# Weight pieces stored one after the other, X loaded in the weights' queue, and the first FFN weights held until a transfer has landed

**Trace summary.** How to read it: one execution, slowest core, us unless ns; L and a number is a source line. 1 busy time by engine, 2 the same in 40 slices (tenths; PEclk the granted TensorE clock), 3 DMA queues, 4 the chain that set the end, 5 groups by cost and what they waited for, 6 DMA issues and landing times.

```text
span 1971.4 us, 27871 instructions; the slowest of 8 cores (1948.6 to 1971.4 us)
## 1 busy us (share of the span) xinstructions
PE 1683.1 (85%) x10184; PEld 816.5 (41%) x10184; DVE 985.4 (50%) x1615; ACT 589.7 (30%) x834; POOL 83.7 (4%) x112
## 2 busy tenths in 40 slices
PE   1487875959799999998888888987789999999986
PEld 0134533523344444443344443443334444444443
DVE  1346672683543446435555655564635433453457
ACT  1334562673511101113323342424442111111143
POOL 1000010000000000000000000000000000000000
PEclk8698987988899999999988999999989999999998
DMA  9964599015451315440337662347240302241013
GB/s 165 148 173 91 78 157 217 28 49 162 65 71 23 54 27 78 64 76 5 43 86 131 128 150 65 128 86 171 86 86 1 65 1 33 36 75 20 1 50 123
DMA packets 108202, 162.39 MB, mean 82 GB/s; under 512 B 3328, under 2 KB 82944, under 8 KB 103298
## 3 DMA queue, kind: packets, MB, share of 16 engines
q0 software_dynamic: 79696, 104.48, 31.7%
q1 hardware_dynamic: 28372, 56.12, 9.3%
HBM read 214.07 MB, written 27.72 MB: 123 GB/s over the span
## 4 chain that ended last, share of the span: by engine, by line
PE 66%; DMA 10%; DVE 10%; ACT 8%; issue 5%; DVEq 0%; ACTq 0%; POOL 0%; SPq 0%; POOLq 0%
PE PS L443 62%; PE PS L452 4%; DMA Wada<-w_ada 3%; DMA Wpw<-w_pw 2%; DMA scr_b<-BBR 1%; ACT L464 1%; DMA scr_z<-ZT 1%; ACT HF L464 1%; DVE X L480 1%; DVE gTM L480 1%; DVE ST L1429 1%; DVE gRS L486 1%; ACT HB L464 1%; DMA Wgo<-scr_wo 1%; DVE fRS L486 1%
## 5 line engine op out<-in xcount | busy, mean ns | idle before, releaser
L443 PE MATMUL PS<-HF,Wg 128*128 128x512 bf16 x1408 | 340.3, 385 | 32.4 <-ACT HF L464 31.4
L443 PE MATMUL PS<-HF,Wu 128*128 128x512 bf16 x1408 | 335.2, 381 | 0.0
L443 PE MATMUL PS<-HID,Wd 128*128 128x512 bf16 (+1 forms) x1440 | 319.5, 379 | 15.8 <-DVE HID L468 14.4
L468 DVE TENSOR_TENSOR HID<-SGT,PS 128x512 bf16<-128x512 f32 x176 | 120.7, 687 | 407.2 <-PE PS L443 381.9
L480 DVE SCALAR_TENSOR_TENSOR X<-PS,MOD,X 128x512 f32<-128x512 f32 (+1 forms) x392 | 262.7, 733 | 104.0 <-PE PS L443 103.9
L464 ACT ACTIVATE SGT<-PS 128x512 f32<-128x512 f32 x176 | 104.7, 596 | 693.1 <-PE PS L443 629.6
L443 PEld LDWEIGHTS PS<-HF,Wg 128*128 128x128 bf16 x1408 | 138.2, 99 | 201.0 <-issue 42.6
L443 PEld LDWEIGHTS PS<-HID,Wd 128*128 128x128 bf16 x1440 | 140.9, 99 | 183.5 <-issue 28.9
L443 PEld LDWEIGHTS PS<-HF,Wu 128*128 128x128 bf16 x1408 | 138.5, 98 | 169.5 <-issue 7.1
L443 PE MATMUL PS<-HB,Wpw 128*128 128x512 bf16 x512 | 122.6, 400 | 36.9 <-DMA Wpw<-w_pw 23.7
L443 PE MATMUL PS<-Wv,H 128*128 128x512 bf16 x512 | 125.1, 389 | 17.7 <-DVE MOD L468 11.5
(11 more groups left out here) (181 smaller groups left out, 1434.7 us busy)
## 6 DMA issues: line engine op xcount, KB each, us to landing
Wada<-w_ada POOLq DMA_DIRECT2D x24, 1024.0 KB, 12.1
Wgu<-scr_wu POOLq DMA_DIRECT2D x12, 1024.0 KB, 5.3
Wgo<-scr_wo POOLq DMA_DIRECT2D x12, 1024.0 KB, 5.2
X<-xp SPq DMA_DIRECT2D x10, 1024.0 KB, 20.1
Wg<-w_gate POOLq DMA_DIRECT2D x10, 1024.0 KB, 12.1
Wu<-w_up POOLq DMA_DIRECT2D x10, 1024.0 KB, 14.6
Wd<-w_down POOLq DMA_DIRECT2D x10, 1024.0 KB, 11.4
Wpw<-w_pw POOLq DMA_DIRECT2D x6, 1024.0 KB, 23.4
```

Of the source, the lines that this page charges most:

```text
L443: ins = pe.matmul(out, lhsT=l, rhs=r, start=(first and i == 0), stop=(last and i == n - 1))
L468: return S.comp('dve', lambda v, o=out, a=in0, b=in1, op=op: v.tensor_tensor(out=o, in0=a, in1=b, op=op), reads, writes)
```

**Starting point.**

- median of 3 runs: 1973.54 us (1970.57 to 1976.2)
- the profiled execution's own time: 1972.97 us
- its span, slowest core: 1971.4 us (cores 1948.6 to 1971.4)
- TensorE busy: 1683.1 us, 85%
- VectorE, ScalarE busy: 985.4 us, 589.7 us
- GpSimd's DMA queue (q0): 79696 packets, 104.48 MB, 31.7% of 16 engines' span
- SyncE's DMA queue (q1): 28372 packets, 56.12 MB, 9.3%
- one modulation piece (Wada), issue to landing: 12.1 us median, 1024 KB
- chain that ended last, by engine: PE 66%, DMA 10%, DVE 10%, ACT 8%, issue 5%

**Computes.**

```python
def conv_module(h, ctx, w_pw1, b_pw1, w_dw, b_dw, ln_g, ln_b, w_pw2, b_pw2):
    a = h @ w_pw1 + b_pw1                                   # (B, T, 2D)
    z = a[..., :D_MODEL] * jax.nn.sigmoid(a[..., D_MODEL:])  # GLU -> (B, T, D)
    full = jnp.concatenate([ctx.astype(z.dtype), z], axis=1)  # (B, CTX+T, D)
    y = lax.conv_general_dilated(
        full, w_dw[:, None, :].astype(full.dtype), window_strides=(1,), padding='VALID',
        dimension_numbers=('NWC', 'WIO', 'NWC'), feature_group_count=D_MODEL) + b_dw
    y = jax.nn.silu(layernorm(y, ln_g, ln_b))
    out = y @ w_pw2 + b_pw2
    return out, full[:, -CONV_CTX:, :]

def swiglu(h, w_gate, w_up, w_down):
    return (jax.nn.silu(h @ w_gate) * (h @ w_up)) @ w_down

cs = jax.nn.silu(c)
for i in range(DEPTH):
    mod = cs @ w_ada[i] + b_ada[i]                       # (B, 6D)
    sh1, sc1, g1, sh2, sc2, g2 = jnp.split(mod, 6, axis=-1)
    h = modulate(rmsnorm(x, norm_mix_g[i]), sh1, sc1)
    ...                                                  # conv_module (i = 0), gmlp_module (i = 1)
    x = x + g1[:, None, :] * out
    h = modulate(rmsnorm(x, norm_ffn_g[i]), sh2, sc2)
    x = x + g2[:, None, :] * swiglu(h, ffn_w_gate[i], ffn_w_up[i], ffn_w_down[i])
```

**Change tried.** Every weight tensor is laid out on the host so that one piece is a dense block, with all values of a partition one after the other in DRAM (before, a partition's part of most pieces was 8 rows of 512 f32 in different places). X and the output are stored tile by tile. The loads of X move from SyncE's queue to GpSimd's: tile 0 ahead of the first weight pieces, tile 1 behind the six pieces that fill the arena, tiles 2 and 3 behind the four modulation products, with the convolution's constants after them. The piece ('g', 0, 0), and with it all that follows in the queue, waits until both parts of BBC of the first half have landed.

```diff
+UNIT_CHUNKS = (4, 4, 4, 2, 4, 4)
...
-    xp_d = din("xp", [128, KC, SEQ])
+    xp_d = din("xp", [NTI, 128, KC, NT])
...
-    w_ada_d = din("w_ada", [2, D, 6 * D])
-    w_pw1_d = din("w_pw1", [D, 2 * D])
-    w_pw2_d = din("w_pw2", [D, D])
-    w_in_d = din("w_in", [D, 2 * E])
-    w_out_d = din("w_out", [E, D])
-    w_gate_d = din("w_gate", [2, D, FF])
-    w_up_d = din("w_up", [2, D, FF])
-    w_down_d = din("w_down", [2, FF, D])
-
-    yp_d = dout("yp", [128, KC, SEQ])
+    w_ada_d = din("w_ada", [2, 6, 2, 128, KC * 512])
+    w_pw1_d = din("w_pw1", [4, 128, KC * 512])
+    w_pw2_d = din("w_pw2", [2, 128, KC * 512])
+    w_v_d = din("w_v", [4, 128, 2 * E])
+    w_u_d = din("w_u", [4, 128, KC * 512])
+    w_out_d = din("w_out", [4, 128, EC * 256])
+    w_gate_d = [din("w_gate%d" % u, [2, 128, KC * n * 128]) for u, n in enumerate(UNIT_CHUNKS)]
+    w_up_d = [din("w_up%d" % u, [2, 128, KC * n * 128]) for u, n in enumerate(UNIT_CHUNKS)]
+    w_down_d = [din("w_down%d" % u, [2, 128, n * D]) for u, n in enumerate(UNIT_CHUNKS)]
+
+    yp_d = dout("yp", [NTI, 128, KC, NT])
...
-            return wrows(w_ada_d[l], 0, KC, j * D + h * 512, 512), KC, 512
-        if k == 'pw1':
-            return wrows(w_pw1_d, 0, KC, key[1] * 512, 512), KC, 512
-        if k == 'pw2':
-            return wrows(w_pw2_d, 0, KC, key[1] * 512, 512), KC, 512
+            return w_ada_d[l, j, h], KC, 512
+        if k in ('pw1', 'pw2'):
+            return (w_pw1_d if k == 'pw1' else w_pw2_d)[key[1]], KC, 512
         if k in ('g', 'u'):
             _, l, u = key
-            f0, n = FUNITS[u]
-            return wrows((w_gate_d if k == 'g' else w_up_d)[l], 0, KC, f0 * 128, n * 128), KC, n * 128
+            return (w_gate_d if k == 'g' else w_up_d)[u][l], KC, FUNITS[u][1] * 128
         if k == 'd':
             _, l, u = key
-            f0, n = FUNITS[u]
-            return wrows(w_down_d[l], f0, n, 0, D), n, D
+            return w_down_d[u][l], FUNITS[u][1], D
         if k == 'wv':
-            return wrows(w_in_d, 2 * key[1], 2, E, E), 2, E
+            return w_v_d[key[1]], 2, E
         if k == 'wu':
-            return wrows(w_in_d, 0, KC, key[2] * 512, 512), KC, 512
+            return w_u_d[key[2]], KC, 512
         if k == 'wo':
-            return wrows(w_out_d, 0, EC, key[2] * 256, 256), EC, 256
+            return w_out_d[key[2]], EC, 256
...
+            self.gate = {}
...
+            flat = v.rearrange("p a b -> p (a b)")
             rd = []
             scr = None
             if key[0] in ('wu', 'wo'):
                 skey = (key[0], key[2])
                 if skey not in SCR:
-                    SCR[skey] = (nc.dram_tensor("scr_%s%d" % skey, [128, a, b], BF16, kind="Internal").ap(),
+                    SCR[skey] = (nc.dram_tensor("scr_%s%d" % skey, [128, a * b], BF16, kind="Internal").ap(),
                                  Buf("scr_%s%d" % skey))
                     scr = SCR[skey]
                 else:
-                    src = SCR[skey][0][:, :, :]
+                    src = SCR[skey][0][:, :]
                     rd = [SCR[skey][1]]
-            S.dma('pool', v, src, reads=rd, writes=[buf], sem='A%d' % k)
+            rd = rd + self.gate.get(key, [])
+            S.dma('pool', flat, src, reads=rd, writes=[buf], sem='A%d' % k)
             if scr is not None:
-                S.dma('sp', scr[0][:, :, :], v, reads=[buf], writes=[scr[1]], sem='AW%d' % (len(SCR) % 4))
+                S.dma('sp', scr[0][:, :], flat, reads=[buf], writes=[scr[1]], sem='AW%d' % (len(SCR) % 4))
...
     AR = Arena(weight_plan())
+    for c in (0, 4):
+        S.dma('pool', X[:, c:c + 4, 0:NT], xp_d[0, :, c:c + 4, :], writes=B_X[0][c:c + 4])
     AR.pump()
+    S.dma('pool', X[:, :, NT:2 * NT], xp_d[1, :, :, :], writes=B_X[1])
...
-    for c in (0, 4):
-        S.dma('sp', X[:, c:c + 4, 0:NT], xp_d[:, c:c + 4, 0:NT], writes=B_X[0][c:c + 4])
...
-                S.dma('sp', yp_d[:, c - 1:c + 1, T.t0:T.t0 + NT], T.x3[:, c - 1:c + 1, :], reads=T.xb[c - 1:c + 1])
+                S.dma('sp', yp_d[T.idx, :, c - 1:c + 1, :], T.x3[:, c - 1:c + 1, :], reads=T.xb[c - 1:c + 1])
...
-                    S.dma('sp', X[:, c:c + 4, T.t0:T.t0 + NT], xp_d[:, c:c + 4, T.t0:T.t0 + NT], writes=T.xb[c:c + 4])
+                    S.dma('sp', X[:, c:c + 4, T.t0:T.t0 + NT], xp_d[T.idx, :, c:c + 4, :], writes=T.xb[c:c + 4])
...
-            if k == 1:
-                CONST.extend(conv_const())
+        for t in (2, 3):
+            S.dma('pool', pt[t].x3, xp_d[t, :, :, :], writes=B_X[t])
+        CONST.extend(conv_const())
         for _ in g0:
             pass
-        S.dma('sp', pt[1].x3, xp_d[:, :, NT:2 * NT], reads=[B_MOD[0][0]], writes=B_X[1])
...
-        S.dma('sp', pt[2].x3, xp_d[:, :, 2 * NT:3 * NT], writes=B_X[2])
...
-        S.dma('sp', pt[3].x3, xp_d[:, :, 3 * NT:4 * NT], writes=B_X[3])
...
         finish_half(0)
+        AR.gate[('g', 0, 0)] = [b for _, b in BBC[0]]
         steps(c1, 4)
         for h in range(4):
             AR.release(('pw1', h))
...
-        'w_ada': f(w_ada), 'w_pw1': f(conv_w_pw1[0]), 'w_pw2': f(conv_w_pw2[0]),
-        'w_in': f(gmlp_w_in[0]), 'w_out': f(gmlp_w_out[0]),
...
+        'w_ada': f(w_ada).reshape(2, KC, 128, 6, 2, 512).transpose(0, 3, 4, 2, 1, 5).reshape(2, 6, 2, 128, -1),
+        'w_pw1': f(conv_w_pw1[0]).reshape(KC, 128, 4, 512).transpose(2, 1, 0, 3).reshape(4, 128, -1),
...
```

More of the change, by code:

```diff
@@ L317, in ps_next4 @@
         return g * 4
-    def wrows(w2d, r0, nk, c0, ncol):
-        return w2d[r0 * 128:(r0 + nk) * 128, c0:c0 + ncol].rearrange("(k p) m -> p k m", p=128)
     FUNITS = []
     _f = 0
-    for _n in (4, 4, 4, 2, 4, 4):
+    for _n in UNIT_CHUNKS:
         FUNITS.append((_f, _n))
@@ L803, in out @@
                 if c % 2 == 1:
-                    S.dma('sp', yp_d[:, c - 1:c + 1, T.t0 + h * W:T.t0 + (h + 1) * W], T.x3[:, c - 1:c + 1, cols[h]],
+                    S.dma('sp', yp_d[T.idx, :, c - 1:c + 1, cols[h]], T.x3[:, c - 1:c + 1, cols[h]],
                           reads=[b_x[c - 1][h], b_x[c][h]])
@@ L1664 @@
         'pp': pp, 'rw': rw, 'wsT': wsT, 'tril': tril, 'wk': wk, 'de': de, 'oq': oq,
-        'w_ada': f(w_ada), 'w_pw1': f(conv_w_pw1[0]), 'w_pw2': f(conv_w_pw2[0]),
-        'w_in': f(gmlp_w_in[0]), 'w_out': f(gmlp_w_out[0]),
-        'w_gate': f(ffn_w_gate), 'w_up': f(ffn_w_up), 'w_down': f(ffn_w_down),
-    }
+        'w_ada': f(w_ada).reshape(2, KC, 128, 6, 2, 512).transpose(0, 3, 4, 2, 1, 5).reshape(2, 6, 2, 128, -1),
+        'w_pw1': f(conv_w_pw1[0]).reshape(KC, 128, 4, 512).transpose(2, 1, 0, 3).reshape(4, 128, -1),
+        'w_pw2': f(conv_w_pw2[0]).reshape(KC, 128, 2, 512).transpose(2, 1, 0, 3).reshape(2, 128, -1),
+        'w_v': f(gmlp_w_in[0])[:, E:].reshape(4, 2, 128, E).transpose(0, 2, 1, 3).reshape(4, 128, -1),
+        'w_u': f(gmlp_w_in[0])[:, :E].reshape(KC, 128, 4, 512).transpose(2, 1, 0, 3).reshape(4, 128, -1),
+        'w_out': f(gmlp_w_out[0]).reshape(EC, 128, 4, 256).transpose(2, 1, 0, 3).reshape(4, 128, -1),
+    }
+    f0 = 0
+    for u, n in enumerate(UNIT_CHUNKS):
+        cols = slice(f0 * 128, (f0 + n) * 128)
+        for nm, w in (('w_gate', ffn_w_gate), ('w_up', ffn_w_up)):
+            shared['%s%d' % (nm, u)] = f(w[:, :, cols]).reshape(2, KC, 128, n * 128).transpose(0, 2, 1, 3).reshape(2, 128, -1)
+        shared['w_down%d' % u] = f(ffn_w_down[:, cols]).reshape(2, n, 128, D).transpose(0, 2, 1, 3).reshape(2, 128, -1)
+        f0 += n
+    shared = {k: f(v) for k, v in shared.items()}
     in_maps = []
     for i in range(NCORES):
-        xp = np.ascontiguousarray(x_prompt[i][ORDER].reshape(SEQ, KC, 128).transpose(2, 1, 0))
+        xp = np.ascontiguousarray(x_prompt[i][ORDER].reshape(NTI, NT, KC, 128).transpose(0, 3, 2, 1))
         xs = np.ascontiguousarray(x_sample[i * NS:(i + 1) * NS, 0].reshape(NS, KC, 128).transpose(2, 1, 0))
@@ L1686 @@
     for i in range(NCORES):
-        y_prompt[i, ORDER] = R[i]['yp'].transpose(2, 1, 0).reshape(SEQ, D)
+        y_prompt[i, ORDER] = R[i]['yp'].transpose(0, 3, 2, 1).reshape(SEQ, D)
     y_sample = np.concatenate([R[i]['ys'].transpose(2, 1, 0).reshape(NS, 1, D) for i in range(NCORES)], 0)
```

**Outcome.** The kernel now needs 2.3% less time.

The changed kernel took 1929.32 us (median; the kernel before 1974.45 us beside it), a ratio of 0.977 with a 95% interval of 0.9749 to 0.9791: 45 us less. One of its four executions took 2010.62 us, at a lower granted clock on one die (0.89 to 0.90 instead of about 0.95); the ratios here leave such executions out. The profiled execution has a span of 1927.7 us, on core 1.

The account below looks back on a forecast made before the run. The prediction took DMA to bound two stretches, the first 72 us and 283 to 333 us, and TensorE the rest. Gains of 22 + 15 = 37 us, less a little for the clock, gave 1936 us, range 1912 to 1956.

Parts of the forecast that it names:

- The sum of 37 us: Whole kernel: 22 us gained in the loads of the start plus 15 us in the wait for BBC.
- The exchange, forecast 15 us: Stretch 283 to 333 us: holding back three FFN pieces (3 of 10.3 MB) takes 15 us off the wait for BBC.
- near 445 us: After the wait for BBC: the held FFN pieces are needed only near 445 us, so nothing later waits for them.
- The start, forecast 22 us from the order alone: First 72 us: loads in order of need start the first product at 49 us; it and the 104.3 us move about 22 us.
- the dense layout counted at nothing: Both DMA-bound stretches: dense pieces counted at nothing, as rows do not tell packets from bytes; faster loading would add gain.
- The way to the other side: Start and reload of X: early X delays the first norm about 12 us, held weights collide; 1983 us, slower 0.04.
- The clock took nothing back: Whole kernel: the clock may take back a little of the 37 us, being 0.50 in the idle stretch.

**Why the prediction was right, and the step of it that was not.**

**The main cause.** The change takes TensorE's idle time out at two places, 17.8 us before the first product of the convolution and 20.0 us before the first product from BBC (means over the cores), out of 45 us in the medians. "The first product of the convolution" is here the first that reads ZR, behind all loads of the start; "the exchange" is the stretch from there to the first product from BBC. The second place is the hold's: with the hold alone taken away the ratio to the kernel before was 0.9877 instead of 0.977, which is 21 us, and the exchange went from 148.2 to 171.2 us. With the old order of loads and the new layout, the hold was worth 21 us as well (1.0024 without it, 0.9919 with it). The first place needs the layout and the order together: the order and the hold in the old layout brought the convolution's first product forward by 0.9 us (5.1 us when tiles 2 and 3 of X stayed at their old place), the layout alone put it back by 11.9 us and made the kernel no faster (ratio 1.0024), and both brought it forward by 17.8 us. The sum of 37 us came near the 37.8 us of the two places partly by luck: one term was 4 us too large and the other 5 us too small.

**The exchange, forecast 15 us, measured 20.** The forecast was that weight pieces, loaded for later, slow the transfers of the exchange, and that holding three of them back frees their share of the bytes. The mechanism was right. In the kernel before, six weight pieces were issued between 264 and 295 us, beside the exchange of BBR to BBC, and the DMA engines were full (0.99). With the last four of them held back, the store of BBR took 6.6 us instead of 19.3. The hold does this in the old layout as well: with it and the new order the exchange took 149.9 us, 168.2 in the kernel before. The term was too small by 5 us. It counted three pieces in MB as written, where the source has twice as many bytes, and a modulation piece behind the three was held back too; no run shows which of the two makes the 5 us. That nothing later would wait for the held pieces was right: from BBC to the end took 1628 us after and 1632 us before. The margin was smaller than the forecast had it: it put their first use near 445 us, but the first FFN product started at 396.8 us in the kernel before, and in the changed one at 360.1 us (core 0), 64 us after the first held piece was issued.

**The start, forecast 22 us from the order alone, with the dense layout counted at nothing.** The size came out near, 17.8 us, but this step was wrong, and that it came near is luck. The forecast had the needed bytes arrive first, at the rate of before, and so put the first product of the first convolution weights at 49 us (69.8 before, mean of the cores); with the new order in the old layout it came at 60.3 us, and with the layout at 52.1. One error is arithmetic. The forecast's own terms (one tile of X, six pieces, the parameters) add up to 8.8 MB and not 8.3, which gives 52 us. And the bytes were summed as written, where X counts as much as it reads and a weight piece half. Taking 4 of the 12.15 MB that had arrived by 72 us as X, 0.45 as parameters and the other 7.7 as weights, 4 + 0.45 + 15.4 = 19.85 MB had been read; the first product needs 2.1 + 0.45 + 6 x 2.1 = 15.1 MB of them, which gives 72 x 15.1 / 19.85 = 55 us from the same figures. The other error is the layout. It is worth 8.2 us at this product, in two parts: tile 0 of X was complete at 13.5 us instead of 19.7, and from there to the product it took 38.6 us instead of 40.6. The second part goes with the rate: while weights alone arrived, GpSimd's queue moved 168 GB/s as written in the new layout and 156 in the old. In the first part the bytes came out of order: by 19.7 us the queue had moved 3.1 MB in the old layout, 1.0 of it weights issued behind tile 0, and in the new one 2.3 MB by 13.0 us, 0.2 of it weights (cores 0 and 4). The profile had shown 79696 packets for 104.48 MB, and the forecast took that for undecidable rather than giving it a price.

**What the order costs without the layout.** With order and hold in the old layout, the gain of 9.5 us at the first product of the first convolution weights was gone at the convolution. Tile 1 of X came late, so that its products started only 5.3 us earlier than before. And tiles 2 and 3, which the new order loads early, still filled the engines when ZT was first stored, which took 21.3 us on the slowest core instead of 3.9. With tiles 2 and 3 loaded late, 5.1 us of the gain remained. In the dense layout no difference is clear of the noise between loading these two tiles late and early (ratio 0.9745 and 0.977, intervals overlapping).

**What the layout costs without the order.** X in a queue of its own fell behind the dense weight pieces: with the layout alone, tile 0 was complete at 52.5 us instead of 29.9 (means over the cores). Its statistics stand ahead of the modulation products on TensorE, whose end frees the weight slots, so the weights stood still too. The load of tile 1 waits for the first of these products, and its squares started 11 us later than before; that is the loss of 11.9 us. The change puts X into the weights' own queue, ahead of the weights that can wait. The Trainium skill (DMA: Bandwidth & Descriptors, "Queues, rings and completion order") says that a DMA engine serves the queues it has work for in turn, a packet at a time. This agrees with the trace in direction only: on core 4, from 3 us until tile 0 had come, the packets that passed in GpSimd's and in SyncE's queue were 2691 and 1318 in the kernel before (until 31 us) and 864 and 1353 with the layout alone (until 52 us). With fewer and larger packets beside it, SyncE's queue fell from 86 to 50 GB/s and GpSimd's rose from 97 to 128 as written. It was not one packet for one packet, and whether the profile's packets are those that the Trainium skill means is not shown.

**The way to the other side** that the forecast named (X ahead of the weights delays the first norm, and the held weights collide with later loads: 1983 us) did not happen. With X ahead of the weights the last of the four modulation products came at 47.7 us in the old layout, as in the kernel before, and at 40.2 us in the new one (slowest core of each). The clock took nothing back either; the mean granted clock of the dies was 0.946 and 0.942 before and 0.952 on both after.

**What stays open.** Which half of the layout matters (the weights' or that of X) was not separated, though X takes as many packets in either layout; nor whether it is the size of the packets or the addresses that they read. Why small-packet transfers in one queue pass each other more than dense ones is not shown. With the new order, the hold and tiles 2 and 3 late, the layout was worth 25 us, and only 12 of them are at the start: the rest lies behind the first product from BBC, at no place that a run names.

**What to carry to other kernels.**

When a stretch has a DMA share near 1, sum the bytes on the side that is larger (a casting load reads twice what it writes), and price the packets too, by the GB/s of a stretch in which one queue fills the engines (here 156 against 168). The queue's share of the engines divided by its MB says too much: it differs by 18% here, because packet times overlap (DMA share 1.13 against 1.01). Here the larger packets of one queue took engine time from the small ones of another, so a new layout of bulk loads and the queue of the latency-critical load belong to one change: at the start the order with the hold gave 0.9 us (5.1 at best), the layout alone lost 11.9, and all together gave 17.8. A prefetch that is not needed for 100 us should wait until the exchange that TensorE waits for has landed: that was one line and 21 us.

**What the runs showed of the hardware.**

- GpSimd's queue, mostly loads that cast f32 to bf16, moved 156 GB/s as written (mean of the cores, DMA share 1.13 to 1.15) while only weights in small packets arrived, and 168 GB/s (1.01 to 1.02) with dense ones: 8% more. Over the whole kernel its packets took 31.7% x 1971.4 = 625 us of the 16 engines for 104.48 MB in 79696 packets (1.3 KB as written), and 26.7% x 1982.5 = 529 us in 15440 (6.8 KB), with X in SyncE's queue in both.
- The same 8.39 MB of X are 4176 packets in SyncE's queue (28372 against 24196) and 2128 in GpSimd's (17568 against 15440), in both layouts.
- A 2.1 MB load of X in SyncE's queue, beside weights in GpSimd's, was complete at 29.9 us when the weights came in small packets and at 52.5 us when they came in dense ones (means over the cores).
- In the changed kernel GpSimd's queue delivered pieces of 2.1 MB as read about 6.3 us apart at the start (landings seen at 33.2 and 58.5 us with three between), 331 GB/s. The Trainium skill (DMA: Bandwidth & Descriptors, "Specifications") gives about 358 GB/s as the limit of a core's share of HBM; the trace is 8% below it. If that limit holds here, at most that much more could come from any layout in this stretch, by estimate.
